# The last channel tile of a convolution goes from SBUF straight to its place instead of through DRAM

**Profile.** The page is one execution under the profiler, slowest core; times in us unless marked ns, Lnnn a source line. Parts: engine busy times, 40 slices in busy tenths (PEclk is TensorE's granted clock), DMA queues, the critical chain, the costliest instruction groups (busy, mean ns, idle before and its releaser), DMA issues.

```text
span 1345.6 us, 20102 instructions; the slowest of 8 cores (1335.0 to 1345.6 us)
## 1 busy us (share of the span) xinstructions
PE 1161.5 (86%) x7152; PEld 641.0 (48%) x7152; DVE 546.5 (41%) x1055; ACT 425.9 (32%) x791; POOL 347.5 (26%) x333
## 2 busy tenths in 40 slices
PE   1989999999986666547999999999999999659896
PEld 1544444445543333313444666666666666434342
DVE  1323333000006666615667122322233224459996
ACT  1311111121136656601222212222222222356764
POOL 1211111000012222210000034533443355414564
PEclk9989999999995555578999999999999999869999
DMA  9795322464019200077441859975676466671333
GB/s 124 114 158 81 52 37 47 66 105 63 1 15 153 37 1 1 1 192 144 157 156 69 136 92 140 142 138 85 101 120 105 87 109 120 122 202 69 132 102 156
DMA packets 104141, 132.36 MB, mean 98 GB/s; under 512 B 6414, under 2 KB 93070, under 8 KB 98990
## 3 DMA queue, kind: packets, MB, share of 16 engines
q0 software_dynamic: 66288, 69.54, 36.8%
q1 hardware_dynamic: 37756, 61.54, 15.2%
HBM read 172.03 MB, written 29.70 MB: 150 GB/s over the span
## 4 chain that ended last, share of the span: by engine, by line
PE 67%; DVE 13%; DMA 8%; issue 7%; ACT 4%; DVEq 0%; POOL 0%; ACTq 0%; SPq 0%; POOLq 0%
PE psA L519 23%; PE pg L662 9%; PE pa L662 9%; PE pC L645 9%; PE pb L662 9%; PE pc L674 5%; DVE rD L1010 5%; DMA W4c<-waout 2%; DVE Dsb L1005 2%; PE pE L730 2%; DMA cs<-cst 2%; DMA xb<-xcat 2%; DMA W<-wina 2%; DVE zt L1110 1%; DVE x32e L917 1%
## 5 line engine op out<-in xcount | busy, mean ns | idle before, releaser
L519 PE MATMUL psA<-W,B 128*128 128x512 bf16 x896 | 205.5, 390 | 1.1 <-DMA W<-wina 1.1
L519 PEld LDWEIGHTS psA<-W,B 128*128 128x128 bf16 x896 | 89.1, 101 | 108.2 <-issue 12.5
L1208 POOL TENSOR_TENSOR E<-cmask,wpolys 128x1152 bf16<-128x1152 bf16 x64 | 133.7, 2120 | 0.4
L519 PE MATMUL psA<-B,W 128*128 128x512 bf16 (+1 forms) x768 | 125.0, 326 | 1.8 <-DVE t L989 1.8
L662 PE MATMUL pa<-x1T,cw 128*128 128x368 bf16 (+1 forms) x768 | 125.8, 316 | 0.4 <-issue 0.4
L662 PE MATMUL pb<-x1T,cw 128*128 128x368 bf16 (+1 forms) x768 | 125.8, 316 | 0.0
L662 PE MATMUL pg<-x1T,cw 128*128 128x368 bf16 (+1 forms) x768 | 125.8, 316 | 0.0
L730 PE MATMUL pE<-Wk,G 128*128 128x512 bf16 x512 | 113.2, 383 | 3.9 <-DVE x32e L917 2.2
L645 PE MATMUL pC<-W,B 128*128 128x512 bf16 x432 | 96.2, 383 | 2.5 <-POOL B L1190 2.5
L662 PEld LDWEIGHTS pa<-x1T,cw 128*128 128x128 bf16 x768 | 74.5, 97 | 42.8 <-issue 0.9
L662 PEld LDWEIGHTS pb<-x1T,cw 128*128 128x128 bf16 x768 | 74.7, 97 | 42.2
(11 more groups left out here) (135 smaller groups left out, 1490.6 us busy)
## 6 DMA issues: line engine op xcount, KB each, us to landing
cw<-cwin POOLq DMA_DIRECT2D x16, 1536.0 KB, 16.0
W<-wina POOLq DMA_DIRECT2D x10, 2048.0 KB, 19.2
x32c<-xcat SPq DMA_DIRECT2D x9, 1024.0 KB, 5.1
x1s<-x32c SPq DMA_DIRECT2D x9, 1024.0 KB, 4.4
x32e<-x1s SPq DMA_DIRECT2D x8, 1024.0 KB, 4.8
y_p<-x32e SPq DMA_DIRECT2D x8, 1024.0 KB, 3.9
W<-waout POOLq DMA_DIRECT2D x3, 2048.0 KB, 30.6
xb<-xcat POOLq DMA_DIRECT2D x10, 512.0 KB, 7.2
```

The source lines that it names most:

```text
L519: ins = pe.matmul(psA[g % 3][:, 0:cols], lhsT=lhsT(kk), rhs=rhs(kk), start=(kk == 0), stop=(kk == 15))
L1208: pool.tensor_tensor(out=E4[k % NE][:], in0=cmask[:].unsqueeze(1).broadcast_to([128, 36, 32]), in1=wpoly[:, k, :].unsqueeze(2).broadcast_t ...
```

**Timings so far.**

| | before |
|---|---|
| device time, median of 3 | 1351.01 us (1347.56, 1351.01, 1444.66) |
| the profiled execution's own time | 1346.66 us |
| its span, slowest core (core 3) | 1345.6 us (cores: 1335.0 to 1345.6) |
| busy: PE, DVE, ACT, POOL | 86%, 41%, 32%, 26% |
| the chain that ended last: PE, DVE, DMA, issue | 67%, 13%, 8%, 7% |
| mean granted TensorE clock, cores | 0.905 to 0.910 |

**Computes.**

```python
def conv_tail(u_padded, g, w_dw, b_dw, ln_g, ln_b, w_out):
    c = lax.conv_general_dilated(u_padded, w_dw[:, None, :], window_strides=(1,), padding='VALID',
                                 dimension_numbers=('NWC', 'WIO', 'NWC'), feature_group_count=CONV_CH)
    c = layer_norm(c + b_dw, ln_g, ln_b)
    return (jax.nn.silu(c) * jax.nn.silu(g)) @ w_out
```

**Patch.** The results of channel tile 15 go from `cst` to `Cn` by SBUF-to-SBUF transfers, one for each block and time phase, 16 in all, each of 32 partitions with 280 bf16 values. Tiles 0 to 14 go through DRAM as before. VectorE's wait counts the transfers of the last quarter anew: seven odd tiles with 4 transfers and one with 16 make 44 transfers, 704.

```diff
         def results_back(ct):
             for b in range(4):
                 sp.wait_ge(c_act, 4 * ct + b + 1)
+                if ct == 15:
+                    for s in range(4):
+                        sp.dma_start(out=Cn[32 * b:32 * b + 32, ct, s, :], in_=cst[b][32 * s:32 * s + 32, :]
+                                     ).then_inc(c_ld[1], 16)
+                    continue
                 if ct >= 2 and b == 0:
                     sp.wait_ge(c_ld[ct % 2], 64 * (ct // 2))
                 sp.dma_start(out=cs[ct % 2][b], in_=cst[b][:]).then_inc(c_st[b], 16)
-            for b in range(4):
+            for b in range(4 if ct < 15 else 0):
                 sp.wait_ge(c_st[b], 16 * (ct + 1))
                 sp.dma_start(out=Cn[32 * b:32 * b + 32, ct, :, :],
                              in_=cs[ct % 2][b].rearrange("(s c) t -> c s t", s=4)).then_inc(c_ld[ct % 2], 16)
@@
                 if n == 0:
                     dve.wait_ge(c_ld[0], 64 * (2 * q + 2))
-                    dve.wait_ge(c_ld[1], 64 * (2 * q + 2))
+                    dve.wait_ge(c_ld[1], 64 * (2 * q + 2) if q < 3 else 704)
```

**Forecast.** The prediction took VectorE's path, idle 3.06 us for the last channel tile, to set the end between convolution and last projection; about 1348.5 us less 2.5 gives 1346 us, range 1342 to 1352.

**After the run.** The edit hardly moved the run time (-0.2%).

With the change the kernel takes 1346.1 us, against 1348.37 us before (medians of 20 runs each). The ratio is 0.998, 95% interval 0.9973 to 0.9987: 2.7 us faster, between 1.8 and 3.6 us. The medians are over all 20 runs; the ratio leaves out two slow ones of each kernel, all above 1400 us.

What follows compares the result with a forecast made beforehand.

Steps and rivals of the forecast that it cites:

- VectorE's wait sets the end here: Between convolution and last projection, VectorE idles 3.06 us for the last channel tile; TensorE's first output matmul waits behind it.
- the way through DRAM is dear because of the weight loads: 25.1 us weight loads fill the DMA engines until about 1186, so a write lands 13.1 us after issue; second hop 4.4 us.
- the last of sixteen issues comes 7.4 us after the first: Sixteen issues for tile 15 at 0.46 us each make 7.4 us, the last near 1182.7, inside the weight loads.
- the tile is home when the weight loads have drained: Tile 15's direct transfers, same bytes and queue as the first hop, are home near 1189 to 1190.5, when weight loads have drained.
- 2.5 of 3.06 us are gained: Gain capped by VectorE's 3.06 us idle before the fourth quarter; estimated 2.5 us, all reaching the end.
- The other side: Each small transfer lands 13.8 us after issue, the last at 1196.5, 3 us later: 1351.5 us; no separate chance given.
- the change moves nothing else: Only tile 15's second hop goes; tile 14 stays through DRAM, transfers start at 1175.28 as before, ScalarE's staging buffer waits remain.

**Why the prediction was right.**

The outcome, 2.7 us faster (ratio 0.998, interval 0.9973 to 0.9987), has one main cause: VectorE waits less for the last channel tile before it can normalise the fourth quarter of the first output tile, 1.39 us instead of 3.63 (means of eight cores), and the first output matmul comes 2.4 us earlier; from there to the end every core takes as long as before, 142.3 us in the mean. The wait is shorter because the tile no longer makes a second hop, which could only begin when the first had come through behind the weight loads: in the profile of before the reads went out 13.9 us behind the writes, and the tile was home 4.4 us after that. Now it is home about 3.2 us behind the last weight load, and the quarter starts 16.47 us after SyncE's first issue instead of 18.82. With the direct transfers cut in half, 32 instead of 16, that wait grew by 5.1 us and the time by 5.5 (3.2 to 7.8), with 142.3 us behind the first output matmul again: the wait passes to the end one for one.

- **That VectorE's wait sets the end here.** Right. The kernel with 32 transfers shows it by time. Taking the rest of the wait away, with the last tile not brought back at all, brought the first output matmul 1.36 us earlier for 1.39 us of wait; the time, 0.7 us lower, is too small a difference to tell by itself.
- **That the way through DRAM is dear because of the weight loads.** Right. With these loads issued behind the convolution, a write landed 2.2 us after its issue instead of 13.1, and VectorE waited 0.39 us instead of 3.63, both hops in place. It was no gain (ratio 0.9996), as TensorE then waited 12.8 us for the weights. The Trainium skill's page "DMA: Bandwidth & Descriptors", section "Issuing engines are not separate DMA queues", says that transfers issued from different engines run on the same 16 DMA engines and interleave. The trace agrees: loads issued by GpSimd make SyncE's writes six times as slow (13.1 us against 2.2).
- **That the last of sixteen issues comes 7.4 us after the first.** Too small. The estimate took 0.46 us from the writes to DRAM; one issue of a direct transfer took 0.59 us and the pace was 0.65, so sixteen took 10.4 us.
- **That the tile is home when the weight loads have drained, 13.7 to 15.2 us after the first issue.** Nearly. That the loads hold the tile was right: with four of the sixteen issued by ScalarE, SyncE's issues ended 2.7 us sooner and the quarter started only 0.25 us sooner. But home is not when the loads have drained, and they drain some 2 us later than the prediction read from a median of 25.1 us: in the profile of before the last of them took 27.8 us. With the change the last weight load landed 13.2 us after SyncE's first issue (mean of eight cores); the sixteen came in one by one, some 0.2 us apart, the last 3.2 us behind it, and the fourth quarter started at 16.47. And the issues end so near the drain that twice as many do set the end.
- **That 2.5 of 3.06 us are gained.** The mechanism is right, the closeness of the number is in part luck, as two errors of size cancelled. The wait of 3.06 us was that of one core; the mean of eight was 3.63. And the transfers came home 1.3 to 2.8 us later than thought. By the prediction's own landing time the whole 3.06 us would have gone; it took off 0.56 us without saying for what, and 1.39 us stayed. The gain in the wait is 2.24 us.
- **The other side, each small transfer landing 13.8 us after its issue and the kernel 3 us slower.** Didn't come: on the profiled core only the first took 12.3 us, and the last landed after 5.8, since the loads were done 2.6 us after its issue.
- **That the change moves nothing else.** Not quite: SyncE's queue is free 5.7 us sooner for its next loads, another way to the same gain that the prediction doesn't name. It is not the cause: with these loads held until the last tile was home, nearly as late as before the change, the ratio was 0.9979.

**What to carry to other kernels.**

Before a hop through DRAM is taken out, look at what else is on the DMA engines: here a hop cost 13 us beside weight loads and 2 us without them. Count issues as well as bytes, and ask what starts while they go on: at 0.65 us each, sixteen fitted into the time that the loads took anyhow, and 32 made the kernel 0.4% slower than sixteen. With the loads moved behind the convolution, the eight issues of the way through DRAM were mostly out before them, and the sixteen direct ones were overtaken (wait 0.39 against 1.94 us). For a difference of 2 us on eight cores, compare the wait on every core, not the span of the slowest.

**What the runs showed of the hardware that wasn't expected.**

- An issue on SyncE's queue took 0.59 us (median) for a direct transfer between SBUF partitions, 0.32 for the write of a whole block to DRAM with the DMA engines quiet (0.46 beside the loads). It took 0.59 us too with half the partitions, and 0.61 us on ScalarE's queue. The Trainium skill's page "DMA: Bandwidth & Descriptors", section "Rules for kernel authors", advises to coalesce transfers under 64 KB, as they are mostly overhead. The trace agrees: 8.8 KB at a time instead of 17.5 lost 5.1 us. The change itself goes the other way: beside the weight loads, sixteen transfers of 17.5 KB without a second hop beat eight of 70 KB with one by 2.4 us.
- Small transfers issued on SyncE's queue while GpSimd's weight loads were in flight came in only with the end of these loads: on each of the eight cores the first of the sixteen landed within 1 us of the last weight load, though issued some 13 us before, and the last 3.0 to 3.4 us behind it, about 0.2 us for each.
- Weights landed later the sooner 4 MB of other loads followed them: 33.1 us after issue where these loads started 1.1 us behind them (on one core's timeline), 28.5 where they started 6.2 us behind, and TensorE waited 12.8 and 8.04 us for them. The two kernels differ in other ways too, so that the 4 MB are the cause is read from the traces and not tried by itself.
